# One weight load for the query, key and value projections of the first two token groups

### What is the reference?

```python
h = rms_norm(x, norm_mix)
qa, ka, va, qg, kg, vg, glr, rg = jnp.split(h @ w_in, offsets, axis=-1)    # w_in: 1024 x 3088
o_a = moba_attention(qa, ka, va, rp_table)          # 8 heads of 64, blocks of 256 keys, own + top 3 past
o_g = gla_chunked(qg, kg, vg, log_a)                # 4 heads, gated linear attention
o_g = rms_norm(o_g, g_norm) * silu(rg)
x = x + concat(o_a, o_g) @ w_out
h = rms_norm(x, norm_xattn); m = rms_norm(mem, norm_mem)
kx, vx = split(m @ w_xkv)                           # 4 heads of 256
x = x + softmax((h @ w_xq) kx^T / 16) vx @ w_xo
x = x + relu(rms_norm(x, norm_mlp) @ w_up)**2 @ w_down       # w_up: 1024 x 4096
return rms_norm(x, norm_final)
```

### What does the change do?

The first two groups are normed early and their queries, keys and values are projected from the same three slabs. The second group's tokens come at the start (`xsecond`), into `xt`, `px` and a new buffer `hM`. The first three w_in slabs are read in f32 at their first two uses (groups one and two together, then group three) and stored as a copy at the second. The first group's normed tokens lie in the `HC` half of `hAC`, the memory's in `hM`; the second group's queries lie in `QTx2`, a part of `VA`. The memory tokens and the kept products lie in the upper half of `KTx` (keys 1024 to 2047), so the indicator rows of that half (`blk2`) are loaded after those products are stored, and the keys of the third group wait for the stores. A row of `VA` is now 8 heads of 66 (64 values, a one, a spare) where it was 4 pairs of 192.

```diff
-        at = 0 if name == "w_in" else row % 2
+        at = (1 if c0 < 1536 else 0) if name == "w_in" else row % 2
@@
+    def project_first_two():
+        n0 = P.n_of("norm2")
+        a = [dict(s=0, g=g) for g in range(2)]
+        w = [P.slab("w_in", 512 * c) for c in range(3)]
+        for c in range(8):
+            if c % 2 == 0 and c:
+                norm2(0, HA, c // 2 - 1)
+            if c % 2 == 0:
+                norm1("pre", 0, 1, c // 2, ("xt", "px", "h0", "h1")[c // 2])
+            if c < 4:
+                P.add("qp", bank=P.pool(), frees=("qp.act", "qp.dve"), w=w[0], c=c, xn=n0, **a[0])
+            else:
+                P.add("kp", bank=P.pool(), frees=("kp.act", "kp.dve"), w=w[1], c=c - 4, **a[0])
+        norm2(0, HA, 3)
+        n1 = P.n_of("norm2")
+        for c in range(4):
+            P.add("qp", bank=P.pool(), frees=("qp.act", "qp.dve"), w=w[0], c=c, xn=n1, **a[1])
+        P.add("memload")
+        for c in range(4):
+            P.add("kp", bank=P.pool(), frees=("kp.act", "kp.dve"), w=w[1], c=c, **a[1])
+        for g in range(2):
+            for t in range(4):
+                P.add("vp", bank=P.pool(), frees=("vp.act",), w=w[2], t=t, **a[g])
@@ memory_products
                 slot(1, 1)
-                between(next(calls))
@@ arrange
     xload(0, 0, 1, 2, 3)
+    P.add("xsecond")
@@
-            steps = project_qkv(i, f.slot if i == 1 else nothing)
-            next(steps)
             if i == 0:
-                P.add("memload")
-            if i >= 2:
-                last_fin(i - 2)
-            next(steps)
-            if i == 1:
+                project_first_two()
+            elif i == 1:
                 P.totals[0] = f.end()
-                P.add("ones")
+                heads_across()
                 P.ring = [3] + P.ring
-            for _ in steps:
-                pass
+            else:
+                if i == 2:
+                    P.add("ones", at=P.n_of("qk"))
+                for n, _ in enumerate(project_qkv(i, nothing)):
+                    if n == 0:
+                        last_fin(i - 2)
@@
-            memory_products(f.slot, next_norm)
+            memory_products(f.slot)
@@ build
-        VA = sb("VA", [128, NT, 4, 192], BF16)
+        VA = sb("VA", [128, NT, 8, 66], BF16)
+        hM = sb("hM", [128, 8, G], BF16)
+        h_in = [hAC[:, HA], hAC[:, HC], hM[:, :, :]]
+        QTx2 = VA[:, :, :, :].rearrange("p a h d -> p (a h d)")[:, 8 * 528:8 * 528 + 4096].rearrange("p (h c) -> p h c", c=G)
+        def keep_slice(n, k):
+            return KTx[:, 4 * n + k // 2, 1024 + k % 2 * 512:1536 + k % 2 * 512]
@@ ScalarE and VectorE
                 elif j.kind == "kp":
+                    if j.n == 8:
+                        e.wait_ge(S["keepA"], 64)
+                        e.wait_ge(S["keepB"], 48)
@@ SyncE
+                elif j.kind == "xsecond":
+                    for t, buf in enumerate(("xt", "px", "h0", "h1")):
+                        e.dma_start(out=tile_in[buf], in_=x_d[0, G + t * 128:G + (t + 1) * 128, :]).then_inc(S[buf], 16)
                 elif j.kind == "memload":
-                    e.wait_ge(S["qp.pe"], 1)
+                    e.wait_ge(S["w2"], 16)
@@
-                elif j.kind == "kp" and j.n == 1:
+                elif j.kind == "kp" and j.n == 7:
                     e.dma_start(out=t5b[:].rearrange("p a b -> p (a b)"), in_=t5_d).then_inc(S["t5in"], 16)
@@ GpSimd
-                        e.dma_start(out=KTx[64:73, h, :], in_=blk_d).then_inc(S["blk"], 16)
+                        e.dma_start(out=KTx[64:73, h, 0:1024], in_=blk_d[:, 0:1024]).then_inc(S["blk"], 16)
@@
                     e.wait_ge(S["keepD"], 16)
+                    for h in range(8):
+                        e.dma_start(out=KTx[64:73, h, 1024:T], in_=blk_d[:, 1024:T]).then_inc(S["blk2"], 16)
```

More of the change, by code:

```diff
@@ L25 @@
 TT = 4
-HA, HC = 0, 1
+HA, HC, HM = 0, 1, 2
 @dataclass
@@ L362, in filler, with memory_products @@
         return Filler(attention(i), 8 * (4 * (i % NG) + 4) + 3, linear(i, norms), 2 + 4 * (9 if norms else 7), totals.get(i))
-    def memory_products(slot, between):
+    def memory_products(slot):
         hn = P.n_of("norm2")
-        calls = iter(range(100))
         def halves(kind, w, n, **kw):
@@ L509, in arrange @@
         if t:
-            norm2(0, HA, t - 1)
-    norm2(0, HA, TT - 1)
+            norm2(0, HC, t - 1)
+    norm2(0, HC, TT - 1)
     f = None
@@ L551, in between @@
             if t is not None:
-                norm2(1 if ci >= 0 else 3, HC, t)
+                norm2(1 if ci >= 0 else 3, HC if ci >= 0 else HM, t)
                 if ci < 0 and t < 2:
-                    norm1("mem", 1, 0, t, ("m2", "px")[t])
+                    norm1("mem", 1, 0, t, ("m2", "m3")[t])
         if i < ngrp:
@@ L701, in slot_of, with keep_slab, in_pairs @@
             return kmT[:, :, :] if slot == 3 else wsl[:, slot]
-        keep_AB = VA[:, :, :, :].rearrange("p a h d -> p (a h d)")[:, 3072:11264].rearrange("p (s k c) -> p s k c", s=2, c=512)
-        keep_vw = {(0, 0): keep_AB[:, 0], (0, 1): keep_AB[:, 1], (1, 0): kmT[:, :, :], (1, 1): keep_AB[:, 0]}
+        def keep_slice(n, k):
+            return KTx[:, 4 * n + k // 2, 1024 + k % 2 * 512:1536 + k % 2 * 512]
+        def keep_slab(n):
+            return KTx[:, 4 * n:4 * n + 4, 1024:2048]
+        def in_pairs(row):
+            return row.rearrange("p (h a) c -> p h (a c)", a=2)
+        keep_vw = {(0, 0): 0, (0, 1): 1, (1, 1): 0}
         PTx = sb("PTx", [128, 4, G], BF16)
@@ L707, in build @@
         rtmp = sb("rtmp", [128, 2, G], BF16)
-        VA_f = VA[:, :, :, :].rearrange("p a h d -> p (a h d)")[:, 3072:9216].bitcast(F32)
         tile_in = {"xt": xt[:, :], "px": px[:, :, :].rearrange("p a b -> p (a b)").bitcast(F32),
-                   "m0": VA_f[:, 0:D], "m1": VA_f[:, D:2 * D], "m2": VA_f[:, 2 * D:3 * D]}
+                   "h0": hM_f[:, 0:D], "h1": hM_f[:, D:2 * D]}
+        for m in range(4):
+            tile_in["m%d" % m] = KTx[:, 2 * m:2 * m + 2, 1024:2048].bitcast(F32)
         rlx = sb("rlx", [128, G], F32)
@@ L724, in pe_program @@
                 gi = j.s * NG + j.g
+                h_of = h_in[HC if gi == 0 else HA]
+                q_of = QTx2 if gi == 1 else QTx
                 tsl = slice(j.t * 128, (j.t + 1) * 128)
@@ L736, in pe_program @@
                     for k in range(8):
-                        i = e.matmul(bank[:, :], wk[:, k, j.c * 128:(j.c + 1) * 128], hAC[:, HA, k, :], start=k == 0, stop=k == 7)
+                        i = e.matmul(bank[:, :], wk[:, k, j.c * 128:(j.c + 1) * 128], h_of[:, k, :], start=k == 0, stop=k == 7)
                     i.then_inc(S[j.kind + ".pe"], 1)
@@ L740, in pe_program @@
                     for k in range(8):
-                        i = e.matmul(bank[:, :], hAC[:, HA, k, tsl], wk[:, k, :], start=k == 0, stop=k == 7)
+                        i = e.matmul(bank[:, :], h_of[:, k, tsl], wk[:, k, :], start=k == 0, stop=k == 7)
                     i.then_inc(S[j.kind + ".pe"], 1)
@@ L746, in pe_program @@
                     for k in range(8):
-                        i = e.matmul(bank[0:16, :], wglr[:, k, :], hAC[:, HA, k, :], start=k == 0, stop=k == 7)
+                        i = e.matmul(bank[0:16, :], wglr[:, k, :], h_of[:, k, :], start=k == 0, stop=k == 7)
                     i.then_inc(S["lr.pe"], 1)
@@ L772, in pe_program @@
                             e.wait_ge(S["blk"], 128)
+                        if gi == 2:
+                            e.wait_ge(S["blk2"], 128)
                         if j.g >= 2:
                             e.wait_ge(S["mask"], 128 * (2 * j.s + j.g - 1))
-                    e.matmul(bank[:, j.c:512], KTx[0:73, j.h, tsl], QTx[0:73, j.h, j.c:512],
+                    e.matmul(bank[:, j.c:512], KTx[0:73, j.h, tsl], q_of[0:73, j.h, j.c:512],
                              start=True, stop=True).then_inc(S["qk.pe"], 1)
@@ L779, in pe_program @@
                         e.wait_ge(S["start.dve"], j.s + 1)
-                        if gi:
+                        if gi >= 2:
                             e.wait_ge(S["ones.dve"], 1)
@@ L783, in pe_program @@
                     e.wait_ge(S["ex.act"], j.n + 1)
-                    v0 = (j.h % 2) * 127
                     for q in range(j.c // 128, TT):
                         i = e.matmul(bank[:, q * 65:(q + 1) * 65], PT[:, j.n % 4, q * 128:(q + 1) * 128],
-                                     VA[:, j.t, j.h // 2, v0:v0 + 65], start=j.t == 0 and q == 0, stop=j.t == 4 * j.g + q,
+                                     VA[:, j.t, j.h, 0:65], start=j.t == 0 and q == 0, stop=j.t == 4 * j.g + q,
                                      skip_group_check=True)
@@ L916, in act_program @@
                 gi = j.s * NG + j.g
+                wk0 = 1024 + j.t % 2 * 512 + j.h * MEM
                 if j.kind == "norm1":
@@ L928, in act_program @@
                         src = tile_in[j.buf]
+                    if j.src == "mem":
```

(50 more changed lines are left out.)

35 lines of the change are left out of this document (13 added, 22 removed).

### What does the profiler show before the change?

The page is one execution under the profiler, slowest core; times in us unless marked ns, Lnnn a source line. Parts: engine busy times, 40 slices in busy tenths (PEclk is TensorE's granted clock), DMA queues, the critical chain, the costliest instruction groups (busy, mean ns, idle before and its releaser), DMA issues.

```text
span 2197.3 us, 39269 instructions; the slowest of 8 cores (2172.8 to 2197.3 us)
## 1 busy us (share of the span) xinstructions
PE 2007.8 (91%) x12219; PEld 1007.0 (46%) x12448; DVE 1102.8 (50%) x2167; ACT 969.7 (44%) x2101; POOL 146.8 (7%) x247
## 2 busy tenths in 40 slices
PE   4778899899899999999899998999999998999898
PEld 1334345444455444554455444544455444554443
DVE  3266455453555535546366535555355544455434
ACT  2344254344545356553433345443545436544312
POOL 2000001000000000000000000000000000000000
PEclk9899999999999999999999999999999999999999
DMA  9978659985478632336334642346233442334343
GB/s 204 191 137 213 160 111 181 169 241 171 115 183 197 218 116 104 117 117 217 119 125 154 211 145 106 128 142 203 97 126 135 161 167 96 127 116 144 115 154 115
DMA packets 90191, 332.11 MB, mean 151 GB/s; under 512 B 7480, under 2 KB 47816, under 8 KB 61328
## 3 DMA queue, kind: packets, MB, share of 16 engines
q0 software_dynamic: 70480, 243.62, 41.2%
q1 hardware_dynamic: 19520, 85.98, 11.6%
HBM read 322.32 MB, written 50.33 MB: 170 GB/s over the span
## 4 chain that ended last, share of the span: by engine, by line
PE 73%; DMA 9%; DVE 7%; issue 6%; ACT 5%; ACTq 0%; DVEq 0%; SPq 0%; POOLq 0%
PE pbank L910 18%; PE pbank L902 18%; PE pbank L737 8%; PE pbank L873 5%; PE pbank L775 4%; PE pbank L894 4%; PE pbank L881 4%; PE pbank L741 3%; DMA sb_wsl<-w_up 3%; PE pbank L786 2%; DMA sb_wsl<-w_in 2%; PE pbank L731 2%; DMA wcopy<-sb_VA 1%; DVE sb_hAC L1104 1%; DMA sb_wsl<-w_xkv 1%
## 5 line engine op out<-in xcount | busy, mean ns | idle before, releaser
L981 ACT ACTIVATE sb_PT<-pbank 128x512 bf16<-128x512 f32 (+3 forms) x640 | 328.0, 534 | 418.6 <-DVE pbank L1158 328.1
L902 PE MATMUL pbank<-sb_hAC,sb_wsl 128*128 128x512 bf16 (+2 forms) x2048 | 442.3, 360 | 15.2 <-DMA sb_wsl<-w_up 7.0
L1251 DVE SCALAR_TENSOR_TENSOR sb_x<-pbank,sb_stat,sb_x 128x512 f32<-128x512 f32 x256 | 191.6, 749 | 168.5 <-PE pbank L910 165.0
L902 PEld LDWEIGHTS pbank<-sb_hAC,sb_wsl 128*128 128x128 bf16 x2112 | 186.5, 98 | 193.4 <-issue 20.4
L910 PE MATMUL pbank<-sb_wsl,sb_big 128*128 128x512 bf16 x1119 | 264.3, 379 | 8.4 <-DVE sb_big L1263 4.6
L1263 DVE TENSOR_TENSOR sb_big<-sb_rtmp 128x512 bf16<-128x512 bf16 x256 | 108.6, 425 | 318.6 <-ACT sb_rtmp L1049 318.5
L1049 ACT ACTIVATE sb_rtmp<-pbank 128x512 bf16<-128x512 f32 x256 | 152.5, 597 | 182.5 <-PE pbank L902 176.9
L775 PE MATMUL pbank<-sb_QTx,sb_KTx 73*128 73x512 bf16 (+3 forms) x640 | 220.1, 352 | 1.8 <-ACT sb_PT L981 0.6
L910 PE MATMUL pbank<-sb_kmT,sb_big 128*128 128x512 bf16 x867 | 204.6, 379 | 2.0 <-ACT sb_PT L981 0.3
L737 PE MATMUL pbank<-sb_hAC,sb_wsl 128*128 128x512 bf16 x781 | 186.0, 392 | 10.7 <-DMA sb_wsl<-w_in 7.1
L786 PEld LDWEIGHTS pbank<-sb_VA,sb_PT 128*128 128x128 bf16 x2176 | 142.9, 98 | 110.0 <-issue 22.6
(11 more groups left out here) (162 smaller groups left out, 2223.9 us busy)
## 6 DMA issues: line engine op xcount, KB each, us to landing
sb_wsl<-wcopy POOLq DMA_DIRECT2D x146, 1024.0 KB, 5.6
sb_kmT<-wcopy POOLq DMA_DIRECT2D x45, 1024.0 KB, 5.4
wcopy<-sb_wsl SPq DMA_DIRECT2D x19, 1024.0 KB, 9.9
out<-sb_x SPq DMA_DIRECT2D x32, 512.0 KB, 6.3
sb_x<-x SPq DMA_DIRECT2D x28, 512.0 KB, 8.0
sb_xt<-x SPq DMA_DIRECT2D x27, 512.0 KB, 5.7
sb_wsl<-w_up POOLq DMA_DIRECT2D x12, 1024.0 KB, 17.5
sb_kmT<-w_down POOLq DMA_DIRECT2D x8, 1024.0 KB, 15.1
```

Of the source, the lines that this page charges most:

```text
L902: i = e.matmul(bank[:, c0:c1], wk[:, k, cb * 128:(cb + 1) * 128], hAC[:, HC, k, c0:c1], start=k == 0, stop=k == 7)
L981: e.activation(PT[:, j.n % 4, j.c:512], bank[:, j.c:512], AF.Exp).then_inc(S["ex.act"], 1)
L1251: e.scalar_tensor_tensor(xs, bank[:, :], stat[:, r2:r2 + 1], xs, ALU.mult, ALU.add).then_inc(S["dn.dve"], 1)
```

### How fast was the old version?

| | us |
|---|---|
| median of 3 runs | 2198.75 |
| the runs | 2198.75, 2187.97, 2416.61 |
| the profiled execution, own time | 2199.12 |
| its span (slowest core, 6) | 2197.3 |
| spans of the 8 cores | 2172.8 to 2197.3 |
| TensorE matmul busy (PE) | 2007.8 (91%) |
| VectorE busy (DVE) | 1102.8 (50%) |
| ScalarE busy (ACT) | 969.7 (44%) |

### Did it help?

Change in run time: +0.75%.

The changed kernel took 2209.93 us (median of 6 runs, 2205.71 to 2214.88), the kernel before 2192.53 us in the same comparison. The ratio is 1.0075, 95% interval 1.0052 to 1.0098: 16.5 us slower, where 10 us faster was forecast. The profiled execution's span is 2208.6 us on core 6, again the slowest; the cores span 2188.2 to 2208.6 us. (Executions in which one die of a chip runs at a lower clock, such as the one of 2416.61 us, are left out of every time and ratio given here.)

The account below looks back on a forecast made before the run. The prediction took transfers to bound the kernel's start. From 2198.75 us it took off 20 us there and added 10 us of waits in the third group's projection, about 2188 us, range 2164 to 2207 us.

Parts of the forecast that it names:

- What bounds the start: Start of the kernel: transfers bound it, with a 35.78 us wait for the first w_in slabs and 21.79 us for w_out.
- About 20 us off the start, from the transfers and not from the matmuls: First 240 us: three stores and three reloads of w_in copies go, six times 3.4 us; the w_out wait stays.
- The 2 KB pieces of the stored products I price at nothing: Stores of the kept products: writing them in 2 KB pieces was expected to add no time.
- About half should be absorbed; I charge 10 us: Third group, 440 to 520 us: f32 reads and stores add 23 us of transfers, of which 10 us become waits.
- The other side, as named: Strongest case for slower: kmT's store and w_out's load keep the start's wait, all 23 us are exposed; about 2215 us.
- A price that was a little low: Loads in the first 330 us: with eight copy loads priced like stores, an f32 slab costs some 7.6 us.

### Why was the prediction wrong, and in which steps?

The forecast was 10 us faster, 2188 us, with a range of 2164 to 2207 us; the changed kernel took 2209.93 us, 16.5 us slower by the ratio of 1.0075, which is within the 2% that had a chance of 0.88 and outside the range. The main cause of the loss is the third group: its three w_in slabs are read again in f32 and stored there, amid a stretch already full of transfers. With the copies stored at the first use, and so loaded as bf16 copies by the third group, the kernel took 2190.6 us, a ratio of 1.0008 (interval 0.9991 to 1.0025), and the loss is gone. The main cause that there was no gain to set against it is the order of the ring of weight slots: the first w_out slab went to a slot, the buffer `kmT`, that had to be stored first. With the two w_out slabs in slots already free the kernel took 2188.60 us, a ratio of 0.9990; with both edits 2177.49 us, 0.9939.

- **What bounds the start (in part right).** The prediction took the start for bound by transfers. That held for the hole before the third weight slab in the kernel before, and it was right that 21 us of the second group's matmuls would fall into such holes: PE's waits for slabs of w_in and w_xkv in the first 110 us went from 26.1 to 5.5 us, and with the matmuls done the memory products began at 106.1 us against 103.6. But the 35.78 us that it took for the wait for the first slabs is the load of the fourth, from issue to landing; PE itself stood 13.6 us in front of the third and 4.4 us in front of the fourth. And from 57 us to 106 us the changed kernel's chain is matmuls, so transfers saved there were no longer time saved. With the three stores put back into that stretch the end of the first group's w_out moved by 0.8 us only.
- **"About 20 us off the start, from the transfers and not from the matmuls" (the step that failed).** 27 us of engine time of transfers went from the first 330 us, more than forecast, and the start won 0.3 us by the end of the first group's w_out. What was to be had was about the 21 us of moved matmuls, and to have it, w_out must follow the memory products at once. The prediction saw that the second group's projection "no longer covers" the store of `kmT` and the load behind it, and then charged nothing for that. In the changed kernel PE stood 18.9 us there in the median of the cores, against 3.3 us before. A store of 5.0 us and loads of 21 us, which in the kernel before had run beside the projection between the last memory product and w_out (203.8 to 229.4 us, median of the cores), became the chain. With the w_out slabs in free slots PE's wait there was 1.3 us and 19 us came back in time; in the kernel before the same edit brought nothing (1.0015, interval 0.9995 to 1.0034), because there the cover still stood.
- **"The 2 KB pieces of the stored products I price at nothing" (a term at nothing that has a cost in the kernel before; its cost in the changed one is open).** The kept products moved to a buffer whose rows hold 2 KB at a stretch where it was 8, so a store goes in 3.7 times the packets. In the kernel before, stores in such pieces made the memory products 7 us longer (107.4 against 100.2 us) and the kernel 0.54% slower (interval 0.22% to 0.86%, three runs). The page "DMA: Bandwidth & Descriptors" of the Trainium skill, section "Queues, rings and completion order", says that a DMA engine takes turns between queues packet by packet; by that rule, if the profile's packets are what takes turns, a queue of smaller packets gets less of a shared engine. The traces fit that: the store's engine time was no larger and its landing went from 15 to 21 us while loads ran on the other queue.
- **"About half should be absorbed; I charge 10 us" (mechanism right, size wrong).** The term measured 17 us in the traces (85.1 against 68.0 us, core by core) and 15 us in time. The volume was priced at 23 us, and the shares of the stretches from 400 to 560 us add up to 19 us more of transfers than before (142 against 123 us); what was too small is the part of it that is exposed. PE waited 9.8 us for the slabs read in f32 and 5.7 us for w_out in the median of the cores, where it had not waited before. The second wait was left out of the prediction: a store holds its slot, so the load of w_out was issued 11 us later than before, 22.9 us of waiting for a store in front of it. Behind the two stops of 8.34 and 3.65 us in the slowest core PE ran at a lower granted clock (0.61 and 0.57 over the next 6 to 7 us). With the stores moved to the first use and the f32 reads left, the stretch was 75.0 us and PE's waits in it 6.9 us. So by the traces both parts cost; the time alone shows the f32 reads (10 us), and gives the stores 5 us with an interval that reaches nothing.
- **The other side, as named.** The prediction's case for slower was that the chain of `kmT`'s store and w_out's load keeps the start as it was and that the later transfers are all exposed. That is what happened, with 17 of the 23 us exposed. The mechanism was named and left out of the sum. Its 2215 us does not follow from its terms, 2198.75 and 23, which make 2222, and either number lies outside the range that was given.
- **A price that was a little low.** The loads of copies in the first 330 us are ten, eight into the ring and two into `kmT`, where the sum took eight; by the same working a slab read in f32 then costs 8.0 us and not 7.6. That changes the outcome little.

What no run of its own explains: how much of the 19 us at w_out would remain if the kept products landed sooner, and how the 15 us of the third group divide between the stores and the f32 reads.

### What carries over to other kernels?

When work is moved out of a stretch, ask what ran behind it: a store and a load that were free under 21 us of matmuls were the whole of the next wait, and one line of slot order was worth 19 us after the move and nothing before it. A weight reread in f32 and stored in a full stretch is charged twice, by its volume and by the slot that its store holds; store it where matmuls bound the time, here in the first 100 us, where three stores moved the end of w_out by 0.8 us. And when a buffer gets a new home, look at the length of its contiguous rows before calling the move free.

### What did the runs show of the hardware that was not expected?

Two transfers of the same volume, 2.10 MB by the queue of stores, took the same engine time in 288 and in 1056 packets (33.5% and 28.9% of 24 us on the same core), and yet the smaller packets landed 5 us later beside a stream of converting loads. As far as these two windows show, the cost of small pieces lay in the share of the engine and not in the work. And short waits were followed by a lower granted clock: behind a stop of PE of 8.34 us it was 0.61 over the next 7 us, and behind one of 3.65 us, which began 13 us after the end of the first, 0.57 over the next 6 us, a mix of the 2.4 GHz of full speed and the 1.2 GHz below it. Eight matmuls took 3.57 us there where they take 1.89.
